# Rotary halves by ScalarE copies instead of a TensorE permutation product in the second blocks of a two-stack transformer kernel

## Chip, cores and metric

The kernel runs on one core of a Trainium2 chip (trn2). The metric is the device time of one execution in microseconds; lower is better. Engines are named as in the profile: PE is TensorE, DVE is VectorE, ACT is ScalarE, POOL is GpSimd, SP issues the weight transfers.

## What is computed

One sequence of 256 tokens, width 1024, float32, goes through two first blocks and then through two second blocks; the second blocks also carry 256 context tokens. The change touches the rotary embedding of the second blocks:

```
def apply_rope(x, cos, sin):
    half = HEAD_DIM // 2
    c = cos[None, :, None, :].astype(x.dtype)
    s = sin[None, :, None, :].astype(x.dtype)
    x1, x2 = x[..., :half], x[..., half:]
    return jnp.concatenate([x1 * c - x2 * s, x2 * c + x1 * s], axis=-1)

def q_heads(p_q, qg, n_heads, n_kv, rope):
    B, n, _ = p_q.shape
    q = rmsnorm(p_q.reshape(B, n, n_heads, HEAD_DIM), qg)
    if rope is not None:
        q = apply_rope(q, *rope)
    return q.reshape(B, n, n_kv, n_heads // n_kv, HEAD_DIM)
```

HEAD_DIM is 64, so a rotated pair is 32 channels and the 32 channels beside them. There are two attentions (a over all keys, b over a window with a sink), each with 8 query heads and 2 key heads. Only the 256 latent tokens are rotated. A gated merge of three branches, an output projection and a layer of 16 experts follow.

## The kernel before

Everything lies with channels on partitions. A tile of 128 partitions holds two heads of 64 channels, and its columns are tokens: 512 (latent and context) or, for the queries of layer 1, 256. Each second block normalises and rotates ten tiles: two of keys (kk 0, kk 1), four of queries a (qa 0 to 3), four of queries b (qb 0 to 3). `raw2[i]` is tile i, in that order.

Work is cut into jobs with a PSUM bank each, in rotation over eight banks, and the list of jobs is written by hand: `dense_jobs(layer)` gives the order of the attention part, `plan` appends the rest, and the number of a job in the list sets its bank. Every engine walks the same list and does its own share of each job, in order, so a wait holds up all that stands behind it on that engine. All products are issued by `mm` (L757 for the transposing ones, L758 for the others), so the trace shows these two lines for all of them. Each float32 product is two matrix instructions in the trace.

The jobs around the change:

- `kk`, `qa`, `qb`: projection of a tile (16 instructions). ScalarE squares the bank into `sq2` (L1557) and copies it into `raw2` (L1558).
- `ss`: product with `block64`, which sums the squares of a head. VectorE takes the mean (L1765 for keys, L2007 for queries), ScalarE computes the root in three table operations (L1426 to L1428), VectorE improves it by a Newton step (L1770, L1771) and scales the tile (L2013).
- `swap`: product with the permutation `swap32` into a bank (two instructions of 256 columns). VectorE turns the tile in `turn_tile`: bank times sine into `rtmp` (L1987), tile times cosine (L1988), sum (L1990).
- `vv`: values of the keys, copied by ScalarE (L1563). `move_key` copies halves of the keys to the other partitions (L1641, L1642).
- `sa`, `sb`: scores of a head and 128 queries. VectorE takes the row maxima (L2026), ScalarE the exponentials (L1594).
- `turna`, `turnb`: the probabilities are transposed; of four tiles ScalarE copies three (L1586) and VectorE the last (L2042).
- `vala`, `valb`: value products of two heads, 16 instructions, and 8 small ones that spread the reciprocal sums. ScalarE copies the bank (L1599), VectorE multiplies (L2048).
- `gatea`, `gateb`: gate projections with a tanh on ScalarE (L1661); `bra`: branch projections.

`dense_jobs` first has a head (keys, the first queries, their norms and turns, the first four scores), and then steps, one for each pair of heads: two transposes, two scores of the next step, a projection (`qb 0` to `qb 3` in some steps, then gates), two transposes, two scores, the value products, then `swap` and `ss` of coming tiles. In layer 0 there are 16 steps, and the qb projections stand in steps 3 to 6; in layer 1 there are 8, and they stand in steps 0 to 3. Weights come in chunks through a ring of six slots that SP refills as TensorE (or VectorE) frees them.

Of the kernel before, what the change touches and what calls it, by code (L numbers as in the profile page):

```python
# [21 lines left out]
ALU = mybir.AluOpType  # L22
# [3 lines left out]
P = 128  # L26
T = 256
# [166 lines left out]
def plan(phase):  # L194
# [11 lines left out]
    elif phase in ("d0", "d1"):  # L206
        layer = int(phase[1])
        out = [("ss1", 0)] + [("ssx", 0)] * layer + dense_jobs(layer) + branch_jobs("b", phase)
        out += [x for t in range(4) for x in [("cc", t), ("cx", t), ("cb", t)]]
        out += branch_jobs("c", phase) + each("out", KT - 1) + first_turns(layer) + [("out", KT - 1)]  # L210
        out += [("logit", 0), ("ss2", 0), ("csh", 0)] + each("lgt", 1 if layer else 2) + last_turns(layer)[:2] + [("afft", 0)] + last_turns(layer)[2:]
        return out + each("pad", -(len(out) + 1) % 8) + [("bcf", 0)]
    else:

        g = int(phase[2])
        out = each("x0", 4) if g == 0 else []
        out += [("eg", 0), ("eu", 0)]
# [180 lines left out]


# [52 lines left out]
def two_stacks(nc, weights, held, const, par1, par2, c_rows, x_cols, positions, out, per):  # L452
    ctx = ExitStack()
    with ctx:
# [110 lines left out]
        rtmp = cst[:, NC_SECOND + 1024:NC_SECOND + 1024 + T]  # L565
        assert NC_SECOND + 1024 + T <= NC_ROOM
# [64 lines left out]
        def weight_part(c, j, m, k):  # L631
# [7 lines left out]
                 "parts_ready", "values_ready", "first_gate")  # L639
# [3 lines left out]
         egate_ready, logits_ready, affinities_ready, parts_ready, values_ready, first_gate) = [book.semaphore(n) for n in names]  # L643
# [107 lines left out]
        def _(pe):  # L751
# [260 lines left out]
            def dense(layer):  # L1012
# [5 lines left out]
                for job, i in dense_jobs(layer):  # L1018
# [28 lines left out]
                    elif job == "swap":  # L1047
                        pe.wait_ge(*(k_scaled if i < 2 else q_scaled).take())
                        product("swap", i, [(R.bank("swap", i)[:, 0:T], [(swap32, raw2[i][:, 0:T])])])
# [323 lines left out]
        def _(act):  # L1373
# [169 lines left out]
            def dense(layer):  # L1543
# [4 lines left out]
                if layer:  # L1548
                    norm_root("ssx", rs2[:, 1, 0:T], sq2[:, 2, 0:T])
                    shifts(0, (1,))  # L1550
                for job, i in dense_jobs(layer):
                    b = job[-1]
                    if (job, i) in NORMED:
# [5 lines left out]
                        if layer and (job, i) == ("qa", 2):  # L1559
                            move_key(1)  # L1560
                    elif job == "vv":
# [3 lines left out]
                        if layer and i == 1:  # L1565
                            move_key(0)
                    elif job == "ss":
# [3 lines left out]
                        if m >= 2:  # L1571

                            act.wait_ge(*(k_scaled if norm_order(layer)[m - 2] < 2 else q_scaled).take())
                        root(ms2[:, m % 2, 0:w], rs2[:, m % 2, 0:w], sq2[:, m % 4, 0:w])
                        if layer == 0 and i in (2, 3):
                            move_key(i - 2)
# [23 lines left out]
                q_scaled.skip(2)  # L1600
# [37 lines left out]
            def move_key(n):  # L1638

                act.wait_ge(*k_ready.take())  # L1640
# [80 lines left out]
        def _(dve):  # L1721
# [262 lines left out]
            def turn_tile(f, job, j):  # L1984

                dve.wait_ge(*R.full(job, j))
                TT(rtmp[:, :], R.bank(job, j)[:, 0:T], const_of("sin"), ALU.mult).then_inc(*R.freed(job, j))  # L1987
                settle(TT(f, f, const_of("cos"), ALU.mult))  # L1988
                dve.wait_ge(*R.evac(job, j))
                return TT(f, f, rtmp[:, :], ALU.add)  # L1990

            def dense(layer):
# [6 lines left out]
                for job, i in dense_jobs(layer):  # L1999
# [15 lines left out]
                    elif job == "swap":  # L2015
                        settle_to(turn_tile(raw2[i][:, 0:T], "swap", i), k_ready if i < 2 else q_ready)
# [452 lines left out]
```

## Time and profile before

| | us |
|---|---|
| median of three runs | 2773.86 |
| the three runs | 2771.05, 2774.17, 2773.86 |
| span of the profiled execution | 2769.5 |
| its own time, outside the span | not given apart |
| PE busy | 2485.1 (90%) |
| DVE busy | 1028.2 (37%) |
| ACT busy | 551.5 (20%) |

The span runs from the first to the last instruction of the profiled execution. Busy time is the time in which an engine works on an instruction; waits are not in it. Shares are means over a span whose parts differ: the page's slices show the DMA engines at 90% or more in the expert layers and mostly at 30% or less in the attention of the second blocks, while TensorE is busy in both. The mean granted clock of TensorE is 0.963 of full speed.

### The profile page before, as it was taken

The page shows a single profiled execution, that of the slowest core. Times are in us where ns is not written, and L with a number is a line of the kernel's source. Part 1 is how long each engine was busy: PE and PEld are TensorE (multiplying, and loading weights), DVE is VectorE, ACT ScalarE, POOL GpSimd, SP SyncE. Part 2 cuts the span into 40 slices and gives each one's busy share as a digit, 9 for nine tenths or more (in the row PEclk, how much of TensorE's full clock was granted, in tenths as well). Part 3 has the DMA queues.
Part 4 walks back from the last instruction along what each step waited for, and adds up shares of the span by engine and source line. Part 5 has one row for each costly group of instructions (what it writes and reads, how often), then busy time and mean ns, then how long its engine had stood idle before and what let it go on. Part 6 is the DMA issues. An engine that isn't in the chain of part 4 may idle for free.

```text
span 2769.5 us, 31704 instructions
## 1 busy us (share of the span) xinstructions
PE 2485.1 (90%) x12974; PEld 1651.5 (60%) x12974; DVE 1028.2 (37%) x2211; ACT 551.5 (20%) x1252; POOL 18.7 (1%) x35
## 2 busy tenths in 40 slices
PE   7999999999999999999998997988899998656565
PEld 5688888868888744555564342432467886323232
DVE  6723550551663255555773120220255443101010
ACT  2412120321211254310011111111354001000000
POOL 0000000000000000000000000000000000000000
PEclk9999999999999999999999999999999999878888
DMA  9535564623755310123535899999822649999997
GB/s 394 226 122 204 221 260 165 273 91 138 280 224 205 118 61 31 61 113 135 211 137 224 328 427 428 427 427 428 356 102 92 259 180 417 427 428 427 427 428 321
DMA packets 54201, 708.07 MB, mean 256 GB/s; under 512 B 5857, under 2 KB 7905, under 8 KB 11441
## 3 DMA queue, kind: packets, MB, share of 16 engines
q1 hardware_dynamic: 49906, 686.61, 60.6%
q0 software_dynamic: 4160, 19.51, 1.9%
q8 instruction: 103, 1.69, 0.2%
q14 instruction: 32, 0.26, 0.0%
HBM read 705.05 MB, written 1.05 MB: 255 GB/s over the span
## 4 chain that ended last, share of the span: by engine, by line
PE 72%; DMA 22%; DVE 4%; ACT 2%; issue 1%; SPq 0%; DVEq 0%; ACTq 0%
PE bank L758 70%; DMA ring<-weights 21%; PE bank L757 1%; DMA X<-x_cols 1%; DVE work L1771 0%; DVE work L1770 0%; DVE ring L1745 0%; DVE work L1875 0%; ACT work L1428 0%; ACT work L1426 0%; ACT work L1427 0%; DVE work L1876 0%; ACT work L1678 0%; ACT work L1557 0%; DVE work L1765 0%
## 5 line engine op out<-in xcount | busy, mean ns | idle before, releaser
L758 PE MATMUL bank<-h,ring 128*128 128x256 f32 (+1 forms) x3664 | 929.5, 413 | 11.1 <-ACT h L1434 9.9
L758 PEld LDWEIGHTS bank<-h,ring 128*128 128x128 f32 x3664 | 697.1, 191 | 232.8 <-issue 150.1
L758 PE MATMUL bank<-ring,work 128*32 128x256 f32 (+1 forms) x4400 | 562.0, 513 | 209.4 <-DMA ring<-weights 205.0
L758 PEld LDWEIGHTS bank<-ring,work 128*32 128x32 f32 (+1 forms) x4400 | 211.5, 132 | 535.6 <-issue 305.3
L758 PE MATMUL bank<-work,ring 128*128 128x256 f32 (+2 forms) x1904 | 494.1, 417 | 2.7 <-ACT work L1507 1.3
L758 PEld LDWEIGHTS bank<-work,ring 128*128 128x128 f32 x1904 | 361.0, 190 | 115.5 <-issue 74.1
L758 PE MATMUL bank<-work 128*128 128x128 f32 (+6 forms) x1416 | 252.5, 390 | 24.0 <-ACT work L1586 5.3
L2278 DVE TENSOR_TENSOR work<-bank,work 128x512 f32<-128x512 f32 (+1 forms) x32 | 17.9, 558 | 596.1 <-ACT work L1668 596.1
L1745 DVE SCALAR_TENSOR_TENSOR ring<-ring,crow 128x1024 f32<-128x1024 f32 x192 | 229.1, 1220 | 19.5 <-DMA ring<-weights 18.7
L758 PEld LDWEIGHTS bank<-work 128*128 128x128 f32 (+3 forms) x1416 | 170.0, 180 | 93.1 <-issue 40.7
L1798 DVE SCALAR_TENSOR_TENSOR X<-bank,mod,X 128x256 f32<-128x256 f32 x136 | 61.2, 481 | 227.3 <-PE bank L758 226.6
L1678 ACT ACTIVATE work<-bank 32x512 f32<-32x512 f32 (+1 forms) x128 | 61.6, 481 | 281.7 <-PE bank L758 280.6
L1949 DVE SCALAR_TENSOR_TENSOR work<-bank,pars,work 128x254 f32<-128x254 f32 (+1 forms) x176 | 76.7, 477 | 106.9 <-ACT work L1523 105.4
L1523 ACT ACTIVATE work<-bank,pars 128x256 f32<-128x256 f32 x88 | 44.8, 559 | 230.4 <-PE bank L758 228.0
L2255 DVE TENSOR_SCALAR work<-bank,gains,mod 128x128 f32<-128x128 f32 x96 | 36.4, 407 | 127.2 <-PE bank L758 126.6
L1668 ACT ACTIVATE work<-bank 128x512 f32<-128x512 f32 (+1 forms) x32 | 15.7, 490 | 335.7 <-PE bank L758 335.7
L758 PE MATMUL bank<-work,cst 128*128 128x256 f32 (+5 forms) x224 | 61.4, 407 | 17.1 <-DVE work L2164 11.4
L757 PEld LDWEIGHTS bank<-cst,work 128*128 128x128 f32 (+1 forms) x452 | 52.2, 142 | 39.6 <-issue 33.0
L757 PE MATMUL bank<-cst,work 128*128 128x128 f32 (+1 forms) x452 | 66.5, 278 | 3.7 <-DVE work L2137 2.7
L1594 ACT ACTIVATE work<-bank,small 128x512 f32<-128x512 f32 (+1 forms) x96 | 57.7, 605 | 25.6 <-DVE small L2026 25.6
L1925 DVE TENSOR_TENSOR work<-bank,work 128x512 f32<-128x512 f32 x16 | 11.1, 691 | 136.8 <-PE bank L758 136.8
L758 PE MATMUL bank<-ring,h 128*128 128x256 f32 (+1 forms) x200 | 60.0, 457 | 0.0
(219 smaller groups left out, 1374.3 us busy)
## 6 DMA issues: line engine op xcount, KB each, us to landing
ring<-weights SPq DMA_DIRECT2D x322, 2048.0 KB, 19.8
ring<-weights SPq DMA_DIRECT2D x8, 1024.0 KB, 12.6
work<-held POOLq DMA_DIRECT2D x4, 768.0 KB, 11.5
h<-held POOLq DMA_DIRECT2D x1, 2048.0 KB, 8.3
h<-held POOLq DMA_DIRECT2D x2, 1024.0 KB, 7.7
work<-held POOLq DMA_DIRECT2D x6, 256.0 KB, 14.4
cst<-held POOLq DMA_DIRECT2D x2, 768.0 KB, 24.1
work<-held POOLq DMA_DIRECT2D x1, 1280.0 KB, 16.1
```

The lines of the kernel that those rows point to most:

```text
L757: ins = nc.tensor.matmul(o, l, r, start=start, stop=stop, is_transpose=True) if turn else \
L758: nc.tensor.matmul(o, l, r, start=start, stop=stop)
L1523: ins = A(cv[:, half * T:(half + 1) * T], up_of(p, half), ACT.Identity, scale=q1(L, "cw", 2 * 2 * FT + i), bias=q1(L, "cb", i))
L1594: A(pr2[:, i % 4, 0:w], R.bank(job, i)[:, 0:w], ACT.Exp, bias=topm[:, u:u + 1], accum_out=sums[:, u:u + 1]).then_inc(*R.freed(job, i))
L1668: A(sge[:, e % 2, 0:wide_n], R.bank("eg", e)[:, 0:wide_n], ACT.Sigmoid).then_inc(*egate_ready.inc())
L1678: ins = A(ye[32 * e:32 * e + 32, s, wide_n * n:wide_n * n + wide_n], R.bank("ey", e)[rows_n * n + 32 * s:rows_n * n + 32 * s + 32, 0:wide_ ...
L1745: ins = STT(junk[:, :] if first else tile, tile, 1.0, row, ALU.mult, ALU.mult, accum_out=to[:, t, s:s + 1])
L1798: ins = STT(X[:, t, c], R.bank(job, t)[:, c], mod[:, tile0 + t, s:s + 1], X[:, t, c], ALU.mult, ALU.add)
L1925: TT(tmp1[:, t % 2], R.bank("br", t)[:, :], sig1[:, t % 2], ALU.mult).then_inc(*R.freed("br", t))
L1949: ins = STT(cv[:, o + back:o + T], up_of(p, half)[:, 0:T - back], q1(L, "cw", (2 - back) * 2 * FT + half * FT + p), cv[:, o + back:o + T], ...
L2255: ins = TS(slots_of(slots_in(layer, d), s), slots_of(R.bank(job, d)[:, 0:2 * P], s), gains[:, d, s:s + 1], mod[:, 24 + d, s:s + 1], ALU.mu ...
L2278: TT(ae[:, e % 2, 0:wide_n], R.bank("eg", e)[:, 0:wide_n], sge[:, e % 2, 0:wide_n], ALU.mult).then_inc(*R.freed("eg", e))
```

## The change

In the second blocks the `swap` job leaves TensorE's list and with it its bank, so every later job of the phase has another bank number. ScalarE gets a branch for the job in its own walk of `dense_jobs`: when tile i is scaled, four copies, each of 32 partitions and 256 columns, write its halves exchanged into one of two buffers `exchanged[i % 2]` in `cst`. The last copy signals `halves_moved`. A batch also waits until the turn that last read its buffer is done. VectorE's `turn_tile` waits for `halves_moved` and multiplies the buffer by the sine in place. As ScalarE now waits for scaled and turned tiles in another order than they are counted, it names the counts with `ahead`. The first blocks keep their permutation product.

```diff
-        out = [("ss1", 0)] + [("ssx", 0)] * layer + dense_jobs(layer) + branch_jobs("b", phase)
+        out = [("ss1", 0)] + [("ssx", 0)] * layer + [x for x in dense_jobs(layer) if x[0] != "swap"] + branch_jobs("b", phase)
...
+    def ahead(self, n):
+
+        return self.sem, self.base + self.taken + n
...
-        rtmp = cst[:, NC_SECOND + 1024:NC_SECOND + 1024 + T]
+        exchanged = [cst[:, NC_SECOND + 1024 + i * T:NC_SECOND + 1024 + (i + 1) * T] for i in range(2)]
...
                     elif job == "swap":
-                        pe.wait_ge(*(k_scaled if i < 2 else q_scaled).take())
-                        product("swap", i, [(R.bank("swap", i)[:, 0:T], [(swap32, raw2[i][:, 0:T])])])
+                        continue
...
+                keys, queries = (k_scaled, k_ready), (q_scaled, q_ready)
+
+                def scaled(i):
+                    return keys[0].ahead(i + 1) if i < 2 else queries[0].ahead(i - 1)
+
...
-                            act.wait_ge(*(k_scaled if norm_order(layer)[m - 2] < 2 else q_scaled).take())
+                            act.wait_ge(*scaled(norm_order(layer)[m - 2]))
...
+                    elif job == "swap":
+
+                        act.wait_ge(*scaled(i))
+                        if i >= 2:
+                            act.wait_ge(*(keys[1].ahead(i - 1) if i < 4 else queries[1].ahead(i - 3)))
+                        for part in range(0, P, 32):
+                            other = part ^ 32
+                            ins = A(exchanged[i % 2][part:part + 32], raw2[i][other:other + 32, 0:T], ACT.Copy)
+                        ins.then_inc(*halves_moved.inc())
...
-            def turn_tile(f, job, j):
-
-                dve.wait_ge(*R.full(job, j))
-                TT(rtmp[:, :], R.bank(job, j)[:, 0:T], const_of("sin"), ALU.mult).then_inc(*R.freed(job, j))
+            def turn_tile(f, j):
+
+                dve.wait_ge(*halves_moved.take())
+                TT(exchanged[j % 2], exchanged[j % 2], const_of("sin"), ALU.mult)
                 settle(TT(f, f, const_of("cos"), ALU.mult))
-                dve.wait_ge(*R.evac(job, j))
-                return TT(f, f, rtmp[:, :], ALU.add)
+                return TT(f, f, exchanged[j % 2], ALU.add)
```

The order of instructions that this gives, at two places. First ScalarE in the head of layer 1, from the copy of `vv 1` (a whole bank of 512 columns) to the root of `ss 4`. Before:

```order
L1563 ACTIVATE work<-bank 128x512 [waits bank4_full]
L1641 ACTIVATE work<-work 64x512 [waits k_ready]
L1642 ACTIVATE work<-work 64x512
L1557 ACTIVATE work<-bank 128x256 [waits bank7_full]
L1558 ACTIVATE work<-bank 128x256
L1641 ACTIVATE work<-work 64x512 [waits k_ready]
L1642 ACTIVATE work<-work 64x512
L1426 ACTIVATE work<-work 128x256 [waits k_scaled,bank1_free]
```

And with the change, from the first key move on, where L1661 and L1662 are the lines of the key move, L1565 and L1566 those of square and copy, L1429 the root:

```order
L1661 ACTIVATE work<-work 64x512 [waits k_ready]
L1662 ACTIVATE work<-work 64x512
L1592 ACTIVATE cst<-work 32x256 [waits k_scaled]
L1592 ACTIVATE cst<-work 32x256 x3
L1592 ACTIVATE cst<-work 32x256 [waits k_ready,q_scaled]
L1592 ACTIVATE cst<-work 32x256 x3
L1565 ACTIVATE work<-bank 128x256 [waits bank4_full]
L1566 ACTIVATE work<-bank 128x256
L1661 ACTIVATE work<-work 64x512 [waits k_ready]
L1662 ACTIVATE work<-work 64x512
L1592 ACTIVATE cst<-work 32x256 [waits k_ready,q_scaled]
L1592 ACTIVATE cst<-work 32x256 x3
```

Three batches of four copies (L1592, for swaps 1, 2 and 3) stand between the key moves, the tile of `qa 2` and the root of `ss 4`.

Second, TensorE at the end of the queries in layer 1, from the value products of step 3 over `swap 8`, `ss 9`, `gatea 0` and `swap 9` to the first transposes of attention b. Before:

```order
L758 MATMUL bank<-cst,small 64x128 [waits parts_ready]
L758 MATMUL bank<-cst,small 64x128 x3
L758 MATMUL bank<-work,cst 128x256 [waits bank7_free,q_scaled]
L758 MATMUL bank<-work,cst 128x256 [waits bank0_free,head_squared]
L758 MATMUL bank<-h,ring 128x256 [waits bank1_free,slot3_full]
L758 MATMUL bank<-h,ring 128x256 x7
L758 MATMUL bank<-work,cst 128x256 [waits bank2_free,q_scaled]
L757 MATMUL bank<-cst,work 128x128 [waits bank3_free,bank7_free]
```

With the change:

```order
L762 MATMUL bank<-cst,small 64x128 [waits parts_ready]
L762 MATMUL bank<-cst,small 64x128 x3
L762 MATMUL bank<-work,cst 128x256 [waits bank7_free,head_squared]
L762 MATMUL bank<-h,ring 128x256 [waits bank0_free,slot3_full]
L762 MATMUL bank<-h,ring 128x256 x7
L761 MATMUL bank<-cst,work 128x128 [waits bank1_free,bank7_free]
```

The two products that wait for `q_scaled` are gone, and the transposes follow the gate projection without a wait for VectorE's scaling in between.

## Rows read from the trace of the kernel before

**Rows 1.** The page: busy time by engine, and the chain that ended last.
```profile
PE 2485.1 (90%) x12974; PEld 1651.5 (60%) x12974; DVE 1028.2 (37%) x2211; ACT 551.5 (20%) x1252; POOL 18.7 (1%) x35
PE 72%; DMA 22%; DVE 4%; ACT 2%; issue 1%; SPq 0%; DVEq 0%; ACTq 0%
```

**Rows 2.** Busy time by stretch: start:end, length, engines, granted clock, DMA share, GB/s.
```profile
944.00:1110.00 166.00, 159.67 (x665) 83.74 (x664) 76.58 (x158) 77.87 (x186) 0.00 (x0) 1.00 0.11 39
1990.00:2106.00 116.00, 110.93 (x560) 78.97 (x561) 65.66 (x148) 62.42 (x154) 2.88 (x4) 1.00 0.27 102
1110.00:1500.00 390.00, 388.45 (x1291) 215.78 (x1290) 227.42 (x429) 53.13 (x136) 4.26 (x8) 1.00 0.38 148
```

**Rows 3.** Timeline of TensorE: start us, duration us, group, idle before and its releaser.
```profile
1010.78 1.95 PE L758 MATMUL bank<-work 128*64 128x256 f32 x16 [2.32 <-DVE work L2042]
...
1061.94 1.08 PE L758 MATMUL bank<-work 128*64 128x256 f32 x8 [0.38 <-ACT work L1586]
...
2041.97 0.70 PE L758 MATMUL bank<-work,cst 128*128 128x256 f32 x2 [1.76 <-ACT work L1557]
...
2043.48 1.13 PE L758 MATMUL bank<-work 64*128 64x512 f32 x4
2044.54 3.72 PE L758 MATMUL bank<-h,ring 128*128 128x256 f32 x16
...
2049.06 3.01 PE L758 MATMUL bank<-work 64*128 64x512 f32 x20
...
2092.15 0.70 PE L758 MATMUL bank<-work,cst 128*128 128x256 f32 x2 [0.86 <-DVE work L2013]
```

**Rows 4.** Timeline of ScalarE: copies on 32, on 64 and on all partitions.
```profile
2348.74 1.53 ACT L1678 ACTIVATE work<-bank 32x256 f32<-32x256 f32 x4 [3.50 <-PE bank L758]
...
979.02 0.63 ACT L1641 ACTIVATE work<-work 64x512 f32<-64x512 f32 x1
979.66 0.63 ACT L1642 ACTIVATE work<-work 64x512 f32<-64x512 f32 x1
...
440.21 0.42 ACT L1410 ACTIVATE h<-X 128x256 f32<-128x256 f32 x1 [26.21 <-DVE X L1798]
440.53 0.20 ACT L1413 ACTIVATE work<-mod 128x8 f32<-128x8 f32 x1
```

**Rows 5.** Timelines of ScalarE and VectorE in step 0 to step 1 of layer 1.
```profile
2052.55 0.38 ACT L1599 ACTIVATE work<-bank 128x256 f32<-128x256 f32 x1 [0.16 <-PE bank L758]
...
2053.30 0.42 DVE L1987 TENSOR_TENSOR cst<-bank,cst 128x256 f32<-128x256 f32 x1
...
2054.55 0.42 DVE L2007 TENSOR_SCALAR work<-bank 128x256 f32<-128x256 f32 x1
...
2059.92 0.38 ACT L1557 ACTIVATE work<-bank 128x256 f32<-128x256 f32 x1
...
2060.45 0.61 ACT L1586 ACTIVATE work<-bank 128x512 f32<-128x512 f32 x1
```

**Rows 6.** Timelines of ScalarE and VectorE in the head of layer 1.
```profile
2028.76 0.60 ACT L1563 ACTIVATE work<-bank 128x512 f32<-128x512 f32 x1 [4.24 <-PE bank L758]
...
2034.83 0.42 DVE L2007 TENSOR_SCALAR work<-bank 128x256 f32<-128x256 f32 x1
...
2042.78 0.42 DVE L2007 TENSOR_SCALAR work<-bank 128x256 f32<-128x256 f32 x1 [1.04 <-PE bank L758]
```

**Rows 7.** Timelines of VectorE and ScalarE in layer 0: head, step 5.
```profile
1004.90 0.69 DVE L2007 TENSOR_SCALAR work<-bank 128x512 f32<-128x512 f32 x1 [0.24 <-PE bank L758]
...
1060.53 0.60 ACT L1557 ACTIVATE work<-bank 128x512 f32<-128x512 f32 x1 [1.11 <-PE bank L758]
```

**Rows 8.** Timeline of TensorE after its longest gap; busy time by stretch there.
```profile
1515.82 1.22 PE L758 MATMUL bank<-work,cst 32*128 32x128 f32 x4 [5.38 <-DVE work L2164]
...
1519.50:1520.50 1.00, 1.00 (x7) 1.00 (x6) 0.00 (x0) 0.00 (x0) 0.00 (x0) 0.50 0.07 16
1521.50:1522.50 1.00, 1.00 (x11) 1.00 (x10) 0.55 (x2) 0.00 (x0) 0.00 (x0) 1.00 0.00 0
```

More of the change, by code:

```diff
@@ L564, in two_stacks @@
         sig2 = cst[:, NC_SECOND:NC_SECOND + 1024].rearrange("p (a b) -> p a b", a=2)
-        rtmp = cst[:, NC_SECOND + 1024:NC_SECOND + 1024 + T]
-        assert NC_SECOND + 1024 + T <= NC_ROOM
+        exchanged = [cst[:, NC_SECOND + 1024 + i * T:NC_SECOND + 1024 + (i + 1) * T] for i in range(2)]
+        assert NC_SECOND + 1024 + 2 * T <= NC_ROOM
         halves = area(15360, 2, T)
@@ L638, in two_stacks @@
                  "angle_ready", "rows_ready", "picked_ready", "egate_ready", "logits_ready", "affinities_ready",
-                 "parts_ready", "values_ready", "first_gate")
+                 "parts_ready", "values_ready", "halves_moved", "first_gate")
         (weights_mixed, tokens_mixed, gates_open, base_kept, head_squared, square_added, raw_ready, next_raw, gain_ready, up_ready, matrix_ready, shift_ready, picks_ready, one_ready, angles_done, logits_copied, sq_ready, tile_squared, sum_ready, next_sum, norm_log, root_ready, h_scaled, h_ready, act_step, dve_step, log_ready, k_moved, softplus_ready,
@@ L642, in two_stacks @@
          merged_ready, conv_ready, gate_ready, hid_ready, c_ready, product_done, angle_ready, rows_ready, picked_ready,
-         egate_ready, logits_ready, affinities_ready, parts_ready, values_ready, first_gate) = [book.semaphore(n) for n in names]
+         egate_ready, logits_ready, affinities_ready, parts_ready, values_ready, halves_moved, first_gate) = [book.semaphore(n) for n in names]
         c_in, const_in, par_in, x_in, second_in, pos_in, out_done = [ctx.enter_context(nc.semaphore(n)) for n in (
@@ L1559, in dense @@
                         if layer and (job, i) == ("qa", 2):
-                            move_key(1)
+                            move_key(1, keys[1].ahead(2))
                     elif job == "vv":
@@ L1565, in dense @@
                         if layer and i == 1:
-                            move_key(0)
+                            move_key(0, keys[1].ahead(1))
                     elif job == "ss":
@@ L1571, in dense @@
                         if m >= 2:
-                            act.wait_ge(*(k_scaled if norm_order(layer)[m - 2] < 2 else q_scaled).take())
+                            act.wait_ge(*scaled(norm_order(layer)[m - 2]))
                         root(ms2[:, m % 2, 0:w], rs2[:, m % 2, 0:w], sq2[:, m % 4, 0:w])
                         if layer == 0 and i in (2, 3):
-                            move_key(i - 2)
+                            move_key(i - 2, keys[1].ahead(i - 1))
+                    elif job == "swap":
[6 more added lines that the diff above has]
+                        ins.then_inc(*halves_moved.inc())
                     elif job in ("gatea", "gateb"):
@@ L1599, in dense @@
                         A(y2[b][:, p, s * T:(s + 1) * T], R.bank(job, i)[:, 0:T], ACT.Copy).then_inc(*values_ready.inc())
-                q_scaled.skip(2)
+                k_scaled.skip(2)
+                k_ready.skip(2)
+                q_scaled.skip(8)
+                q_ready.skip(8)
                 if layer == 0:
@@ L1636, in dense, with move_key @@
                 to_tokens(last_turns(layer)[1:])
-            def move_key(n):
-                act.wait_ge(*k_ready.take())
+            def move_key(n, turned):
+                act.wait_ge(*turned)
                 A(kg2[0:64, n], kf2[64:128, n], ACT.Copy)
@@ L2015, in dense @@
                     elif job == "swap":
-                        settle_to(turn_tile(raw2[i][:, 0:T], "swap", i), k_ready if i < 2 else q_ready)
+                        settle_to(turn_tile(raw2[i][:, 0:T], i), k_ready if i < 2 else q_ready)
                     elif job in ("sa", "sb"):
```

## The prediction

> **What bounds the kernel now.** I read the page's busy line and its chain first: TensorE works 2485.1 of 2769.5 us, and the chain that ended last is 72% TensorE and 22% DMA [rows 1]. ScalarE, busy for 20% of the span, looks like free room. That is a mean, so I read the busy time by stretch next [rows 2]. The change lies in two stretches: the attention of the second blocks, in layer 0 (944 to 1110 us) and in layer 1 (1990 to 2106 us). There TensorE works 159.67 of 166 us and 110.93 of 116 us, DMA is at 11% and 27%, and ScalarE is busy for 47% and 54%. From 1110 to 1500 us TensorE is busy for 388.45 of 390 us, so nothing there takes back a delay. Where weights arrive last, later on, the ring slots that they go to are freed by TensorE's own progress, so a delay in front is passed on too.
>
> The third view is TensorE's timeline [rows 3]. The reader is to see that its few waits here are not for other products but for the softmax: 2.32 us for VectorE's copy of a turned tile in layer 0, 0.38 us for ScalarE's copy of one (L1586) in a step with a qb projection, 1.76 us for ScalarE's squares (L1557) in layer 1, and 0.86 us for VectorE's scaling (L2013), a wait of a swap product itself. The two engines that the change loads already arrive last at many places.
>
> **What it removes.** Twenty swap products of two matrix instructions each. Sixteen instructions of 256 columns take 3.72 us with the tail of the last, about 0.22 each, so a swap is 0.43 us of TensorE, all twenty 8.6 us, and with the wait for L2013 9.5 us [rows 3]. It counts only where TensorE is the last to arrive.
>
> **What it adds.** Eighty ScalarE copies, 32 partitions by 256 columns, SBUF to SBUF. The trace has no such copy. The nearest rows [rows 4]: four 32-partition copies of 256 columns out of a bank take 1.53 us together, 0.38 each, end to end; two 64-partition copies of 512 columns in SBUF take 0.63 each and start 0.64 apart, end to end as well; an SBUF activation of 256 columns on all partitions takes 0.42, but the next starts 0.32 after it. Both kinds on part of the partitions don't overlap, so I take 0.43 each and **1.71 us for four**. The low end is an overlap as on all partitions, 3 x 0.32 + 0.42 = 1.38. The far high end is the 0.64 of twice the columns; for the range I keep 0.50, a third of the way.
>
> The Trainium skill (ScalarE: Activation LUTs, What ACT_TABLE_LOAD costs) says that back-to-back ACTIVATEs overlap by about 93 ns. By that rule four copies take about 1.38 us and the sum below is that of rival 1; the rows on part of the partitions speak against it.
>
> VectorE's three operations of a turn stay, 1.25 us from L1987 to the next norm's mean [rows 5]. But VectorE now waits for the copies, and behind that wait stand, in its queue, this mean and then the row maxima. On ScalarE, behind the copies stand the norm's root, the turned tiles' copies and the exponentials.
>
> **Layer 1, a step with a qb projection** [rows 5]. Now ScalarE copies the values at 2052.55, VectorE turns at 2053.30, the mean is at 2054.55; the chain through root, Newton step, maxima and exponentials ends as the squares start at 2059.92, without a wait, and the turned tile's copy at 2060.45 for 0.61. Then the next value products start, 11.0 us after the last. TensorE has no gap in this loop either: both are the bound. After the change the copies start at 2052.94, when ScalarE's copy of the values is out of the way, end at 2054.65, and the turn starts at 2054.70, **1.40 us later**. TensorE's 0.43 is not seen, because the other chain closes the loop at 12.4. Three such loops: +4.2 us.
>
> **Layer 1, the head.** Today ScalarE copies vv 1 at 2028.76, the mean of ss 4 is at 2034.83 and that of ss 5 at 2042.78 [rows 6]. In the new order (the first listing of the change's section) the copy of vv 1 is at 2028.33 (one swap product less in front) for 0.62, the key move takes 2 x 0.64 to 2030.23, the copies for swap 1 last to 2031.94 and for swap 2 to 2033.65, then square and copy of qa 2 (0.7), a key move to 2035.6 and swap 3 to 2037.35. The third turn ends at 2038.6, and the mean of ss 4 is **3.85 us late**. Maxima, four exponentials and the squares of qa 3 follow back to back, so ss 5 on TensorE, which waits 1.76 for them now, is 3.85 late. Then swap 4's copies (1.71) and turn (1.25) stand where slack was: it ends at 2049.05, and the mean of ss 5 is 6.27 late. Of this 0.8 is slack before the turned tile's copy, which ends at 2055.6; the value products start now at 2050.12 (1.06 after 2049.06, as between 2043.48 and 2044.54): **+5.45 us**.
>
> **Layer 1, the end** (second listing). After the third loop two swaps stand around gate 0. TensorE loses 2 x 0.43 and the 0.86 wait, some 1.8 us, and then waits for ScalarE, where two batches, 3.4 us, come in front of the turned tiles' copies; about 0.8 remains. Layer 1: 5.45 + 4.2 + 0.8 = **+10.4 us**.
>
> **Layer 0** [rows 7]. In the head, swap 3's copies stand behind the copy of qa 2 and swap 4's behind that of qa 3: the mean of ss 5 is at 1008.05 in place of 1004.90, 3.15 late, and the turned tile for which TensorE waits 2.32 today [rows 3] with it. Swap 5 adds 1.36 in the next step, of which 0.65 is slack (VectorE's copy of the turned tile against the value products): +3.85. The next steps have no swap. In steps 5 and 6 ScalarE waits 1.11 us for TensorE before the squares at 1060.53, so of 1.40 only a part shows once TensorE is 0.43 and its 0.38 wait quicker: the loop of 12.59 becomes 12.76, twice +0.17. In step 7 a table load makes ScalarE the bound already: +1.40. Swap 9 lies under a gate projection: -0.43. Sum: **+5.2 us**.
>
> **The sum** is +15.6 us on a span of 2769.5: 2785.1. The three runs have a median of 2773.86, 4.4 us above that span; the profiled execution's time outside its span is not given, so I carry the 4.4 over: **2789.5 us**. About 0.2% (5.5 us) is what a measurement of this kernel can tell from no change.
>
> **Rivals.**
> 1. *The copies overlap.* Fifteen batches are on the chain (six in layer 0, nine in layer 1), 0.34 less each: +10.5, 2784.4. For it stands only the all-partition row.
> 2. *The clock falls in the new gaps.* TensorE will idle for some 4.6 us before the first value products of layer 0 and 5.4 us before ss 5 of layer 1. After the gap of 5.38 us that ended at 1515.82 the granted clock was 0.50 (1.2 GHz) and 7 small products ran per us; at 1.00 (2.4 GHz) 11 did [rows 8]. Some 5 us of work at that rate in each stretch, partly in TensorE's own slack, cost about 2 us each: +4, 2793.5.
> The Trainium skill (TensorE: Matmul & The Clock Gate, Why this matters for your kernels) also warns of idle gaps between bursts; the gap that ended at 1515.82 agrees.
> 3. *The other side: TensorE stays the bound.* The copies fall into ScalarE's idle half, and all twenty products are won: -9.5, 2764.4. It holds if the slack before the squares (L1557) exceeds 1.40 us in the steps. Rows show 1.11 in layer 0 and none in layer 1.
> 4. *It is taken back*, in slack of the heads that I took for bound or where weights arrive last: +1 to +5, 2775 to 2779. Against it: no idle TensorE from 1110 to 1500 us.
>
> **How the numbers follow.** Forecast 0.45, overlap 0.20, clock 0.17, taken back 0.09, TensorE bound 0.09. The range takes in the first three and their bounds: up to 2799 (clock, and copies of 0.50: 15 x 4 x 0.07 = 4.2, rounded), down to 2779 (overlap, and 5 us of layer 0 hidden). Slower by over 0.2%: 0.82, of which 0.01 goes to no change, 0.10; faster 0.09.
>
> **What would show it.** Copies in fours, 0.43 apart. In layer 1 the turns 12.4 us apart, not 11.0, with a wait of TensorE for ScalarE's turned tile of about 1.8 us in each loop; 5.4 us of waiting before ss 5 where 1.76 stood; in layer 0 4.6 us before the first value products. The stretch of layer 0 longer by 5 us, that of layer 1 by 10, the others equal. No new waits for ScalarE: rival 3, and I am wrong. Copies 0.33 apart: rival 1. A clock below 1.00 from 1010 to 1025 or from 2045 to 2055 us: rival 2.

## The result and the profile after

| | before | after |
|---|---|---|
| median, us (4 runs each, one chip) | 2772.60 | 2792.68 |
| lowest to highest | 2771.05 to 2774.17 | 2791.3 to 2796.5 |
| span of the profiled execution | 2769.5 | 2789.4 |

The change makes the kernel slower: the ratio is 1.0077, with a 95% interval of 1.0063 to 1.0091, or 20 us. It was measured twice more, each time beside the kernel before: 1.0045 (1.0031 to 1.0060) and 1.0059 (1.0045 to 1.0073). Single executions of the changed kernel lie between 2782.7 and 2796.5 us in the three measurements. I forecast 2789.5, in a range of 2779 to 2799.

The page of the kernel after, its busy line, its chain, and the group of the new copies (count | busy us, mean ns | idle before), to be read beside [rows 1]:

```profile
PE 2485.0 (89%) x12934; PEld 1647.2 (59%) x12934; DVE 1028.5 (37%) x2211; ACT 583.8 (21%) x1332; POOL 18.7 (1%) x35
PE 69%; DMA 21%; DVE 4%; ACT 4%; issue 1%; SPq 0%; DVEq 0%; ACTq 0%
L1592 ACT ACTIVATE cst<-work 32x256 f32<-32x256 f32 x80 | 33.1, 414 | 1.2
```

ScalarE has gained 32 us of work and is at 21%, still nearly idle by that figure, yet its share of the chain has doubled from 2% to 4%. TensorE has 40 instructions fewer and is as long busy as before, which is the first sign of a lower clock.

To see where the 19.9 us of the span arose, I cut both traces at the same four events: ScalarE's copy of the keys kk 0 into `raw2` at the start of each layer's attention, and its 21st (layer 0) and 11th (layer 1) exponential of the sinks, both behind the last place that the change touches. ScalarE's timeline, before:

```profile
952.14 0.59 ACT L1558 ACTIVATE work<-bank 128x512 f32<-128x512 f32 x1
...
1161.50 0.29 ACT L1593 ACTIVATE small<-pars,small 128x1 f32<-128x1 f32 x1 [2.72 <-DVE small L2029]
...
2005.56 0.59 ACT L1558 ACTIVATE work<-bank 128x512 f32<-128x512 f32 x1
...
2118.64 0.29 ACT L1593 ACTIVATE small<-pars,small 128x1 f32<-128x1 f32 x1 [2.20 <-DVE small L2029]
```

and after:

```profile
954.87 0.59 ACT L1566 ACTIVATE work<-bank 128x512 f32<-128x512 f32 x1
...
1171.07 0.30 ACT L1610 ACTIVATE small<-pars,small 128x1 f32<-128x1 f32 x1 [2.72 <-DVE small L2048]
...
2015.16 0.59 ACT L1566 ACTIVATE work<-bank 128x512 f32<-128x512 f32 x1
...
2140.73 0.29 ACT L1610 ACTIVATE small<-pars,small 128x1 f32<-128x1 f32 x1 [2.20 <-DVE small L2048]
```

The differences of these times give the length of five parts. The first row is in us, the others are differences from it. The same cut was made in the profile of each experiment (told below under its label), and the text calls this table "the cut":

| profile | start | layer 0 | middle | layer 1 | tail | both layers |
|---|---|---|---|---|---|---|
| before | 952.14 | 209.36 | 844.06 | 113.08 | 650.86 | |
| after | +2.73 | +6.84 | +0.03 | +12.49 | -2.19 | +19.33 |
| after_again | +2.72 | +6.82 | +1.41 | +11.63 | -2.28 | +18.45 |
| after_third | +2.56 | +6.81 | +0.07 | +12.46 | -2.00 | +19.27 |
| fill | +2.56 | +6.34 | +2.87 | +10.16 | -3.83 | +16.50 |
| layer0_only | +1.98 | +6.72 | +3.10 | +0.05 | +0.15 | +6.77 |
| layer1_only | -2.65 | +0.01 | +4.71 | +11.63 | -2.30 | +11.64 |
| one_copy | -0.09 | -1.50 | +2.22 | +2.07 | -2.60 | +0.57 |
| two_copies | -5.54 | +0.62 | +1.81 | +6.44 | +1.27 | +7.06 |
| ss_first | +2.53 | +4.97 | +1.81 | +5.88 | -0.49 | +10.85 |
| steps_moved | -5.96 | +2.04 | +3.06 | +1.34 | -1.88 | +3.38 |
| moved_copies | -2.39 | -3.62 | +1.57 | -5.84 | -1.82 | -9.46 |
| moved_again | +0.53 | -1.99 | +3.29 | -5.84 | -1.59 | -7.83 |
| moved_products | +2.86 | -0.60 | +1.87 | -0.27 | -0.66 | -0.87 |

In "start", "middle" and "tail" every kernel has the same code in the same order, and yet these parts differ by up to 8.8, 4.7 and 5.1 us between the profiles. Between profiles of one and the same kernel they differ by up to 2.9, 1.7 and 0.3 us, so that much comes by chance; the kernel before was profiled once, and how much of the rest is chance is not shown. The two layers' attentions vary by 0.03 us and 0.86 us over the three profiles of the changed kernel; over the two profiles of the moved copies layer 0 varies by 1.6 us and layer 1 not at all. So a difference of 1 or 2 us in the cut is no finding by itself. A profile is also one execution only, and the three of the changed kernel are all of executions of 2791.3 to 2791.6 us. With this in mind the cut tells more of a cause than the median does, and the median tells the size.

TensorE's timeline after, at the places of [rows 3] and those that are new (start us, duration us, group, idle before and its releaser):

```profile
1016.64 1.95 PE L762 MATMUL bank<-work 128*64 128x256 f32 x16 [2.91 <-DVE work L2061]
...
1097.23 1.79 PE L762 MATMUL bank<-work 128*64 128x256 f32 x8 [3.02 <-ACT work L1603]
...
2055.16 1.22 PE L762 MATMUL bank<-work,cst 128*128 128x256 f32 x2 [4.99 <-ACT work L1565]
2056.17 1.91 PE L761 MATMUL bank<-cst,work 128*128 128x128 f32 x8
...
2078.01 1.95 PE L762 MATMUL bank<-work 128*64 128x256 f32 x16 [1.87 <-ACT work L1603]
...
2090.40 3.39 PE L762 MATMUL bank<-work 128*64 128x256 f32 x16 [1.87 <-ACT work L1603]
...
2105.75 1.95 PE L762 MATMUL bank<-work 128*64 128x256 f32 x16 [3.14 <-ACT work L1603]
...
2122.38 1.95 PE L762 MATMUL bank<-work 128*64 128x256 f32 x16 [2.65 <-ACT work L1603]
```

The value products of layer 1's steps now wait for ScalarE's copy of a turned tile (L1603), where the first step of [rows 3] (2049.06) has no wait; ss 5 waits 4.99 us for the squares in place of 1.76. Behind some of these gaps the same work takes longer: eight transposes 1.91 us and not 1.04, sixteen value instructions 3.39 and not 1.95. Why it waits is read in the chain of waits; this is one loop of layer 1, from the copy of the values to the next value products (start us, us, what):

```profile
2068.45 0.42 ACT cst L1592
...
2068.87 0.42 ACT cst L1592
...
2069.30 0.41 ACT cst L1592
...
2069.72 0.42 ACT cst L1592
...
2070.17 0.43 DVE cst L2007
...
2071.43 0.44 DVE work L2026
...
2071.89 0.43 ACT work L1429
...
2074.22 0.50 DVE work L2032
2074.72 0.02 issue
2074.74 0.70 DVE small L2045
...
2075.47 1.45 ACT work L1611 x4
...
2077.46 0.50 ACT work L1603
2077.96 0.04 issue
2078.01 2.05 PE bank L762 x17
```

Four copies of 0.42, the turn (L2007 to L2009), the next norm's mean (L2026), root, Newton step and scaling (to L2032), the maxima (L2045), the exponentials (L1611), the copy of the turned tile: no link waits for TensorE. The copies take 1.70 us of the loop's 12.4.

### The profile page after: what moved, and what is told of

The parts are those of the page before. It is cut to its first block, busy times and chain, and to the rows that moved or that the text cites. A ratio compares the mean times of both kernels' runs of the same rounds, so it can differ in the third digit from the quotient of the medians.

```text
span 2789.4 us, 31672 instructions
## 1 busy us (share of the span) xinstructions
PE 2485.0 (89%) x12934; PEld 1647.2 (59%) x12934; DVE 1028.5 (37%) x2211; ACT 583.8 (21%) x1332; POOL 18.7 (1%) x35
## 3 DMA queue, kind: packets, MB, share of 16 engines
q8 instruction: 103, 1.69, 0.2%
## 4 chain that ended last, share of the span: by engine, by line
PE 69%; DMA 21%; DVE 4%; ACT 4%; issue 1%; SPq 0%; DVEq 0%; ACTq 0%
PE bank L762 68%; DMA ring<-weights 21%; PE bank L761 1%; ACT cst L1592 1%; DMA X<-x_cols 1%; ACT work L1611 1%; DVE work L1790 0%; DVE work L1791 0%; ACT work L1429 0%; ACT work L1430 0%; ACT work L1431 0%; DVE small L2045 0%; DVE ring L1765 0%; DVE work L1895 0%; DVE work L1896 0%
## 5 line engine op out<-in xcount | busy, mean ns | idle before, releaser
L1765 DVE SCALAR_TENSOR_TENSOR ring<-ring,crow 128x1024 f32<-128x1024 f32 x192 | 229.2, 1220 | 19.9 <-DMA ring<-weights 19.1
L762 PE MATMUL bank<-work,cst 128*128 128x256 f32 (+4 forms) x184 | 51.5, 415 | 24.7 <-ACT work L1565 11.7
L1611 ACT ACTIVATE work<-bank,small 128x512 f32<-128x512 f32 (+1 forms) x96 | 58.0, 609 | 22.9 <-DVE small L2045 22.9
## 6 DMA issues: line engine op xcount, KB each, us to landing
work<-held POOLq DMA_DIRECT2D x4, 768.0 KB, 11.6
```

The lines of the kernel that those rows point to most:

```text
L762: nc.tensor.matmul(o, l, r, start=start, stop=stop)
L1611: A(pr2[:, i % 4, 0:w], R.bank(job, i)[:, 0:w], ACT.Exp, bias=topm[:, u:u + 1], accum_out=sums[:, u:u + 1]).then_inc(*R.freed(job, i))
L1765: ins = STT(junk[:, :] if first else tile, tile, 1.0, row, ALU.mult, ALU.mult, accum_out=to[:, t, s:s + 1])
```

## The experiments

### How much of the price is the batch's length

```diff
-                        for part in range(0, P, 32):
-                            other = part ^ 32
-                            ins = A(exchanged[i % 2][part:part + 32], raw2[i][other:other + 32, 0:T], ACT.Copy)
+                        ins = A(exchanged[i % 2], raw2[i][:, 0:T], ACT.Copy)
```

> One copy of 128 partitions stands in place of the four of 32; it leaves out the exchange of the halves, so the output is another. Theory (the price is the length of the batch in ScalarE's queue, at 15 places): a batch is 0.42 us and not 1.69, 1.27 less at 15 places is 19.1 us, and the low clock after the new gaps goes as well (3.7 us): 2769 to 2774 us, between 19 and 23 us under the changed kernel. The wait of TensorE before ss 5 of layer 1 is under 2 us in place of 4.99, and the turns of layer 1 stand about 11.1 us apart. Rival (it is the hand-over from ScalarE to VectorE, a wait more on both queues, and not the copies' length): 2785 us or more, the turns still over 12 us apart.

The second form has two copies of 64 partitions.

```diff
+                        for part in range(0, P, 64):
+                            ins = A(exchanged[i % 2][part:part + 64], raw2[i][64 - part:128 - part, 0:T], ACT.Copy)
```

> Two copies of 64 partitions in place of four of 32; it leaves out the exchange within 64 partitions, so the output is another. Theory (length of the batch): if a copy's time goes by its columns and not by its partitions, a batch is 0.85 us, 0.85 less at 15 places is 12.7 us, and part of the clock's 3.7 comes back: 2776 to 2780 us, about halfway between one copy and four. Rival (the hand-over): no difference from one copy. Rival (the threshold: only batches that open a gap with a lower clock cost anything): like one copy too.

Measured: one copy 2771.42 us (ratio to the kernel before 0.9993, 0.9982 to 1.0003), two copies 2779.95 (1.0027, 1.0012 to 1.0041). A copy takes as long on 32 partitions as on 64 or 128: the groups of the two runs, beside the 414 ns above:

```profile
L1590 ACT ACTIVATE cst<-work 128x256 f32<-128x256 f32 x20 | 8.2, 414 | 0.1
```

```profile
L1591 ACT ACTIVATE cst<-work 64x256 f32<-64x256 f32 x40 | 16.6, 415 | 0.7
```

In one place two copies on all 128 partitions follow each other, and there they overlap: two take 0.72 us and not 0.83. The copies on 32 and on 64 partitions don't.

```profile
2030.87 0.72 ACT L1590 ACTIVATE cst<-work 128x256 f32<-128x256 f32 x2
```

By the cut, batches of 0.42, 0.83 and 1.70 us make the two layers +0.6, +7.1 and +19.3 us. That is 6.5 for the second copy and 12.3 for the third and fourth, where 15 places give 15 x 0.41 = 6.2 and 15 x 0.87 = 13.1. So the price goes by the length of the batch. The agreement is rougher than it looks, for part of the 12.3 is the clock: layer 0 has a granted clock of 1.00 with one and with two copies and 0.98 with four, and there the low clock is worth 1.6 us (see the run fill). Without it the third and fourth copy cost 10.7 us against 13.1. A price of the hand-over on top isn't seen: carried on to no length at all, the line ends at 0.6 - 6.2 = -5.6 us, below the kernel before. Neither the rival of the hand-over nor that of a threshold stands. The kernel with one copy also has the new bank numbers and the new waits of the changed one, so these don't make the 19 us either.

Two parts of my expectation were wrong. With one copy, TensorE still waits 3.71 us before ss 5 of layer 1, not under 2. I had left out that TensorE reaches that point 1.2 us earlier, because five swap products (5 x 0.43) no longer stand in front of it; the product itself is only 0.7 us late. And the low clock behind this gap did not go: layer 1's granted clock is 0.97 with one copy, 0.96 with two and with four, and it was 1.00 before.

It also says what the change can win in this order: even with a batch of a single copy, the removal of 8.6 us of products brings nothing (+0.6 us).

### Do the layers add up

A list `COPIED` of layers chooses per layer between copies and products.

```diff
+COPIED = (0,)
...
-        out = [("ss1", 0)] + [("ssx", 0)] * layer + [x for x in dense_jobs(layer) if x[0] != "swap"] + branch_jobs("b", phase)
+        out = [("ss1", 0)] + [("ssx", 0)] * layer + [x for x in dense_jobs(layer) if x[0] != "swap" or layer not in COPIED] + branch_jobs("b", phase)
```

> Copies in layer 0, products in layer 1 as before. Theory: layer 0 costs its predicted +5.2 us and the 1.6 us of low clock after the gap in its step 7, layer 1 nothing: 2779.4 us, 6.8 over the kernel before (with 2 us either way for what the clock does in the first blocks). Rival (the two layers are coupled, a delay of layer 0 is taken back before layer 1): within 2 us of the kernel before, so that all of the 20 us arises in layer 1.

> Copies in layer 1, products in layer 0 as before: the complement of the run with layer 0 alone. Theory (the parts add): 10.4 us of mechanism and about 2 us of low clock, 12.5 over the kernel before, of which the tail takes some 2 back: 2783 to 2786 us. Layer 0 as before. Rival (they do not add, layer 1's gap is of the delay from layer 0): under 2780 us.

Measured: 2781.04 us (1.0030, 1.0018 to 1.0042) with layer 0 alone, 2782.68 (1.0028, 1.0016 to 1.0041) with layer 1 alone, 0.3 us below what I gave for the latter. By the cut layer 0 costs 6.72 and layer 1 11.63; the changed kernel has 6.8 and 11.6 to 12.5 in one execution, so they add. The rival of coupling falls: the other layer keeps its length to 0.05 us. The medians' differences, 7.1 and 8.3 us, add up to 15.4, between the 10.9 and the 20.1 us of the changed kernel's measurements.

### TensorE's clock in the new gaps

```diff
+            def busy(job, i, n):
+                if n:
+                    pe.wait_ge(*R.free(job, i))
+                for _ in range(n):
+                    mm(R.bank(job, i)[:, 0:T], block64, ones_wide, True, True)
...
+                        busy("ss", i, {(0, 5): 4, (1, 4): 4, (1, 5): 10}.get((layer, i), 0))
...
+                        busy(job, i, {(0, "vala", 0): 5, (0, "vala", 1): 2, (0, "vala", 7): 6, (1, "vala", 1): 3, (1, "vala", 2): 3,
+                                      (1, "vala", 3): 6, (1, "valb", 0): 5}.get((layer, job, i), 0))
```

> The changed kernel with products whose results are overwritten, 2 to 10 of 256 columns at nine places in which TensorE now waits for ScalarE. Theory (3.7 us of the loss is TensorE's clock at 1.2 GHz after the new gaps): the granted clock stays at 2.4 GHz through the attention of both layers, the time is about 3.7 us under the changed kernel, 2789 us; the waits themselves stay. Rival (the low clock fell into slack anyway, or the fill is late itself): within 1 us of the changed kernel, or above it.

Measured: 2787.85 us (1.0054, 1.0037 to 1.0072). Against 1.0077, 1.0045 and 1.0059 for the changed kernel the whole time settles nothing; the stretches do. Busy time by stretch (start:end, length, engines, granted clock, DMA share, GB/s), after:

```profile
1010.00:1025.00 15.00, 10.84 (x72) 6.96 (x73) 10.04 (x20) 10.02 (x23) 0.00 (x0) 0.93 0.30 123
1095.00:1105.00 10.00, 7.77 (x34) 4.50 (x35) 4.86 (x14) 7.37 (x18) 0.00 (x0) 0.83 0.01 2
1999.00:2131.00 132.00, 113.88 (x556) 80.13 (x555) 66.25 (x150) 78.66 (x195) 2.88 (x4) 0.96 0.24 91
2055.00:2062.00 7.00, 6.84 (x23) 4.52 (x24) 3.25 (x8) 4.26 (x11) 0.00 (x0) 0.64 0.64 222
2088.00:2096.00 8.00, 6.13 (x40) 3.82 (x36) 2.71 (x6) 5.12 (x15) 0.00 (x0) 0.79 0.00 1
```

and with the fill, for TensorE alone:

```profile
1010.00:1025.00 15.00, 13.65 (x71) 0.89 0.13 56
1095.00:1105.00 10.00, 9.76 (x50) 1.00 0.00 0
1999.00:2131.00 132.00, 126.47 (x629) 1.00 0.25 93
2055.00:2062.00 7.00, 6.33 (x32) 1.00 0.61 260
2088.00:2096.00 8.00, 7.63 (x55) 1.00 0.00 1
```

In layer 1 the clock stays at 1.00 (2.4 GHz) throughout, and the layer costs +10.16 us in place of +12.49. So 2.3 us of layer 1 were work at the lower level (1.2 GHz). In the second profile of the changed kernel, where the layer costs +11.63, it is 1.5. TensorE's timeline with the fill shows the loop as I had worked it out, without the clock:

```profile
2079.54 1.95 PE L762 MATMUL bank<-work 128*64 128x256 f32 x16 [0.37 <-ACT work L1615]
...
2091.94 1.95 PE L762 MATMUL bank<-work 128*64 128x256 f32 x16 [0.37 <-ACT work L1615]
```

The value products are 12.40 us apart, and the same sixteen instructions take 1.95 in both. In layer 0 the fill was itself late: it stood behind the wait for a bank in front of the first value products and pushed them by 1.4 us, of which 1.1 us stayed; the step with the table load, at 1.00 and not 0.83, gave 1.6 back. So only 0.5 us is seen there. My expectation that the clock stays up through both layers failed in layer 0: from 1010 to 1025 us it is 0.89, and ten of the filling products at 1013.81 take 4.11 us, where eight at 1004.52 take 1.89. The edit has ten such places, not the nine that I had written.

### Is it ScalarE's time, or what stands behind the batch

Here the copies stay, eighty as before. `dense_jobs` is given the engine that walks it. For ScalarE the swap of a step stands between the copies of the first turned tiles and the next exponentials, a time in which it waits for VectorE's maxima anyway; for VectorE it stands behind those maxima. The heads are treated alike. The core of the edit:

```diff
-        out += turns[:2] + ahead[:2] + front + turns[2:] + ahead[2:] if front else turns + ahead
+        swap = [("swap", middle[step])] if step in middle else []
+        first, second = ([], swap) if late else (swap, [])
+        out += turns[:2] + first + ahead[:2] + second + front + turns[2:] + ahead[2:] if front else turns + first + ahead + second
```

> The copies stay, but each batch is put earlier in ScalarE's queue, ahead of the row maxima that it used to hold up, and VectorE's turn behind those maxima. Theory (a batch costs because root, maxima and exponentials are queued behind it, not because ScalarE lacks time): no turn lies on the chain any more, TensorE is the bound, the 8.6 us of the products are won and the clock stays: 2763 to 2768 us, faster than both kernels. TensorE's waits for the turned tile's copy are under 0.5 us each in the steps with qb. Rival (ScalarE has no room for 1.69 us in a step, wherever the batch stands: its time is the bound): 2780 us or more.

> The control to the run before it: the same order of jobs on all engines, but with the swap as products on TensorE, as in the kernel before. Theory (most of what the reordering gains with copies is the products' time, and the old order suited the products): 2770 to 2774 us, no more than 3 us under the kernel before, and 6 us or more above the moved copies. Rival (the order alone makes the gain): within 2 us of the moved copies.

Measured: the moved copies 2763.66 us (0.9964, 0.9952 to 0.9977), faster than both kernels; the moved products 2770.89 (0.9985, 0.9975 to 0.9994). The timeline of ScalarE with the moved copies, in a step of layer 1:

```profile
2049.01 1.07 ACT L1621 ACTIVATE work<-bank 128x512 f32<-128x512 f32 x2
2050.10 1.69 ACT L1610 ACTIVATE cst<-work 32x256 f32<-32x256 f32 x4
2051.81 0.69 ACT L1629 ACTIVATE work<-bank,small 128x512 f32<-128x512 f32 x1
```

and of VectorE:

```profile
2050.64 1.29 DVE L2069 TENSOR_REDUCE small<-bank 128x1 f32<-128x512 f32 x2
2051.85 0.42 DVE L2031 TENSOR_TENSOR cst<-cst 128x256 f32<-128x256 f32 x1
```

The batch of 1.69 us is as long as ever, but it lies beside VectorE's maxima (2050.64 to 2051.93). Exponentials and turn both start right behind it, and neither has waited. TensorE has no wait in the first two loops, and they take 10.46 us (the small products behind the values start at 2045.93, 2056.39 and 2066.85), where they took 11.0 before and 12.4 after; in the third it waits 0.50 us, against 1.31 before. The rival that ScalarE has no room falls. The control shows that the order alone, with products, brings 0.9 us of the 7.8 to 9.5 in the cut. Its layer 1 had a lower clock than the kernel before (0.98 against 1.00; behind a gap of 1.76 us the sixteen value instructions at 2087.39 take 3.32 us), so at equal clock the order alone may bring some 2 us. By the medians it brings 3.5, a little more than the 3 that I allowed, and the moved copies another 7.2. So most of the gain is the removed products', as soon as nothing waits for the copies.

> The changed kernel once more, so that the three runs beside it can be compared with it on one chip: 17 to 21 us over the kernel before. A second profile of it tells which of the stretches at a low clock come with the change (after the gaps of the two attentions) and which come by chance (the first blocks, the expert stages).

> The moved copies once more, beside the changed kernel: 8 to 12 us under the kernel before, 26 to 31 under the changed one. If the gain of the first run was chance in the clock of other stages, it is under 5 us now.

Measured on one chip: the changed kernel 2783.04 us (executions near 2783 and near 2790), the moved copies 2763.13 (0.9959, 0.9944 to 0.9975) against 2772.18 for the kernel before. The gain holds. The changed kernel lay under my 17 to 21 us, at 10.9, though its profiled execution took 2791.62 us and has the two layers 18.45 longer; so the moved copies are 19.9 us under it on this chip, and not the 26 to 31 that I gave. None of the executions near 2783 was profiled. The changed kernel was measured a third time.

### Which part of the order matters

The smallest edit puts, in the steps with a qb projection, the norm ahead of the swap (one of its seven lines):

```diff
-                  ([("qb", 1)], [("swap", 6), ("ss", 7)]),
+                  ([("qb", 1)], [("ss", 7), ("swap", 6)]),
```

> The smallest reordering: in the steps with a qb projection the next norm's product, root and Newton step stand ahead of the swap, the heads stay. Theory (the chain mean, root, Newton step, maxima waits for the turn): VectorE's Newton step now runs beside the copies, but the turn still stands ahead of the maxima, so 1.1 to 1.4 us a step come back in five or six steps, and the low clock after layer 1's third: 2785 to 2788 us, 5 to 8 us under the changed kernel. Rival (only ScalarE's busy time counts): as the changed kernel, within 2 us.

The other moves the copies in the steps alone and leaves the heads.

> Only the steps reordered as in the moved copies (copies ahead of the waited maxima, turn behind them), the heads as in the changed kernel. Theory: the steps' 1.40 three times, 0.17 twice, 1.40 in layer 0 and 0.8 at the end of layer 1 (6.7 us) come back, the products' 0.43 is won in each of nine places (some 4 us), and the low clock in the steps goes (2.5 us); the heads keep their loss: 2778 to 2782 us, 11 to 15 under the changed kernel. The rest down to the moved copies, some 16 us, is the heads'. Rival (the heads alone make the loss, and the steps only follow): within 5 us of the changed kernel.

Measured: 2782.15 us (1.0031, 1.0019 to 1.0044) and 2773.40 (1.0003, 0.9992 to 1.0014). Both are below what I gave, by 3 and 5 us; by the cut they take 8.5 and 16.0 us off the changed kernel's 19.3, where I had 5 to 8 and 11 to 15. Norm first, the loops of layer 1 are 11.3 us and not 12.4, since the copies then run while VectorE does the Newton step. That speaks against the rival of ScalarE's busy time alone, but the medians don't settle it: on this chip the changed kernel had 2783.04 us, only 0.9 more, and the intervals of the two ratios overlap. The rival of the heads alone falls by both, as the moved steps are 9.6 us under the changed kernel on this chip. From the moved steps to the fully moved copies the cut gives another 11.2 to 12.8 us, the heads' part, where I had some 16.

### The size once more

> The changed kernel with more executions, since two measurements of it gave +20 us (4 executions) and +11 us (7). Theory (the mechanism is +15.6, and the low clock in the new gaps and elsewhere comes and goes between executions): ratio between 1.0045 and 1.0077, single executions between 2780 and 2797 us. In the profile the attention of layer 0 is 6.5 to 7 us longer than in the kernel before and that of layer 1 10 to 12.5, as in both profiles so far. If it is the other stages that make the difference, these two stretches vary by 3 us or more.

Measured: 2788.81 us (1.0059, 1.0045 to 1.0073), single executions 2785.2 to 2791.5. The layers are +6.81 and +12.46 us long, as in the first profile to 0.03. Whether it is mostly other stages that move the ratio between the measurements stays open: the three profiled executions are all of nearly the same length, and the short ones of the second measurement were not profiled.

## Why the prediction was right, and where not

**The copies**: 0.43 forecast, 0.42 measured, 1.70 for four. They don't overlap, so rival 1 is out. By the Trainium skill's sentence that back-to-back ACTIVATEs overlap (ScalarE: Activation LUTs, What ACT_TABLE_LOAD costs) four would take about 1.38 us, my estimate. Copies on all partitions do overlap, out of a bank (one of 0.38 us at 2064.06 is followed by the next at 2064.32) and within SBUF (the two in 0.72 us with one copy a batch); for copies on part of the partitions the trace differs from the page, and the trace decides.

**The loops of layer 1**: 12.4 forecast, 12.40 in the run at full clock, with waits for the turned tile of 1.87 (forecast 1.8). **The head of layer 1**: ss 5 waits 4.99 us (5.4 forecast). In the offsets of TensorE's events against the start of layer 1's phase it is 3.59 us late (3.85), and the first value products 5.89 late, at full clock 5.25 (5.45). The copies that make it late, swaps 1 and 2 in one run, with VectorE's mean of ss 4 at 2048.01 behind the third batch:

```profile
2039.70 3.41 ACT L1592 ACTIVATE cst<-work 32x256 f32<-32x256 f32 x8
```

**The end of layer 1**: +0.70 between the third loop and the first value products of attention b (0.8). Together +10.16 us at full clock, forecast +10.4.

**Layer 0**: the mean of ss 5 was to be 3.15 us late; it starts at 1010.76, and against 1004.90 [rows 7] and the 2.73 us of the start that is 3.13. The first steps: 3.97 (3.85), steps 5 and 6 +0.17 and +0.16 (0.17 each), step 7 +1.38 (1.40). Layer 0 came to +6.84, forecast +5.2; the 1.6 more lie behind the gap of 3.02 us in step 7, where the clock was 0.83 over 10 us. With the fill, at full clock, the part behind these value products is 0.47 us shorter than before (forecast -0.43, the swap 9).

**The clock** was a rival and not in my sum, at +4 us. It was there: 1.6 us in layer 0 and 2.3 in layer 1, 3.9 together. I had expected it behind the two longest gaps only. In layer 0 the sixteen transposes behind ss 5 took 3.19 us (1.91 with the fill), but that fell into TensorE's own wait of 2.91 us, which is why this wait was not the 4.6 that I gave. What counted was step 7 there, and in layer 1 a gap of 1.87 us besides that of 4.99. So what came was my sum with rival 2 (2793.5 us) and not the sum alone, which I had held for likelier: 15.6 + 3.9 is 19.5, and the two layers measured 19.33. Leaving the clock out of the sum is most of why it was 4.5 us short of the measured difference of 20.1.

**Two terms were chance or wrong.** The step from span to median carried 4.4 us over as if it lay outside the span. Later executions list both: 2791.62 us for a span of 2789.8, so 1.8 lies outside, and the other 2.6 was a profiled execution shorter than the median's. This error pushed the forecast up and so hid part of the missing clock: that 2789.5 lies only 3.2 us under the measured 2792.68 is in part luck. And I gave a measurement 0.2% of uncertainty; the three ratios of the same kernel are 1.0045 to 1.0077, and their differences, 10.9 to 20.1 us, lie on both sides of my 15.6. The upper end of the range, by its own terms 2793.5 + 4.2, is 2797.7 and not 2799.

**Rival 3**, TensorE as the bound and 9.5 us won, failed by the order of the jobs. With the order changed it came true, at -7.8 to -9.5 us in the two layers. **Rival 4** (taken back) fell in its size: it wanted over 10 us taken back. The tail is 2.0 to 2.3 us shorter in all three profiles of the changed kernel, and profiles of one kernel differ by 0.3 us there; whether these 2 us are taken back from the delay or are the one profile of the kernel before stays open.

## What to carry to other kernels

Before moving work to an engine that is idle for four fifths of the time, ask what is queued behind it at the place where it goes: here 1.70 us of copies lengthened layer 1's loops by 1.4 us each in one position (and two of layer 0's by 0.17, where slack took the rest), and by nothing at another where the engine waited for VectorE anyway. Time removed from an engine that has become a waiting one is worth nothing until the waits are gone. Where executions scatter by 10 us, cut the traces at common events and compare the parts, and profile the same kernel more than once to see how far they vary by themselves.

## What was not expected of the hardware

- The duration of a ScalarE copy of 256 columns in SBUF doesn't depend on the partitions: 414, 415 and 414 ns on 32, 64 and 128. Four quarters cost four times the whole, and they lose the overlap that whole copies have: two of those took 0.72 us.
- The same gap doesn't always lower TensorE's clock. In the changed kernel the gap of 1.87 us at 2078.01 is followed by value products of 1.95 us and the one at 2090.40 by 3.39. In a second profile of the same kernel, all three loops' gaps as long as in the first, it is the third:

```profile
2078.69 1.95 PE L762 MATMUL bank<-work 128*64 128x256 f32 x16 [1.86 <-ACT work L1603]
...
2091.08 1.95 PE L762 MATMUL bank<-work 128*64 128x256 f32 x16 [1.86 <-ACT work L1603]
...
2104.75 3.44 PE L762 MATMUL bank<-work 128*64 128x256 f32 x16 [3.14 <-ACT work L1603]
```

- It makes the scatter of whole executions, at least in part. Of 27 executions of the kernel before, 2765.8 to 2778.4 us long, the two fastest have a mean granted clock of 0.967 and 0.965, the two slowest of 0.959. In the first blocks, far ahead of the change, the same sixteen transposes behind the same gap of 2.08 us take 5.31 us before

```profile
573.11 5.31 PE L758 MATMUL bank<-work 128*128 128x128 f32 x16 [2.08 <-issue]
```

and 6.82 us after:

```profile
574.29 6.82 PE L762 MATMUL bank<-work 128*128 128x128 f32 x16 [2.08 <-issue]
```

The changed kernel has 6.82 and 6.87 us there in its other profiles. The moved copies have 4.22 us in one profile and 7.20 in the other, a difference of 2.98 us, and their starts in the cut differ by 2.92: one kernel, the same code, and nearly all of the difference in one place. What decides it at a given gap stays open; no run here varied it.
